# Mixture-of-experts output: accumulate-scatter into a scratch copy, against gather, add and plain scatter into the output itself, with a router fed by un-normalised rows

## The edit

The diff cut to its core (context and repeated parts left out):

```diff
-    xn_dram = nc.dram_tensor("xn_quarters", (TRASH + 4 * P, QD), ...)
-    acc_dram = nc.dram_tensor("out_quarters", (TRASH + 4 * P, QD), ...)
+    xn_dram = nc.dram_tensor("xn_quarters", (TRASH, QD), ...)
+    out_rows = out[0].rearrange("t (q n) -> (t q) n", q=CB)
+    xn_cols = xn_dram.rearrange("(r c q) n -> c r (q n)", c=GW, q=CB)
 # SP
-                                     src[0, ORDER[e]].rearrange("(p k) n -> p k n", p=P)[
-                                         :, 4 * part:4 * part + 4, :])
+                                     src[0, ORDER[e], 512 * part:512 * (part + 1), :].rearrange(
+                                         "(p k) n -> p k n", p=P))
-            sp.wait_ge(xn_out, 8 * NT + 16)
+            sp.wait_ge(xn_out, 8 * NT)
             sp.wait_ge(xn_out1, 8 * NT)
+            fetch(8)
             sp.wait_ge(h2_ps, 2 * NT)
-            fetch(8)
-            for par in range(4):
-                sp.wait_ge(y_in[par], added)
-            for j in range(NT):
-                sp.dma_start(out_cols[QC * j:QC * (j + 1)], acc_dram[T * j:T * (j + 1), :]...)
-            sp.wait_ge(fin_out, 16 * NT)
+            sp.wait_ge(all_out, 1)
 # POOL
-            link(g.iota(tok_id[:], [[P, NT]], base=1, channel_multiplier=1))
+            link(g.iota(tok_id[:], [[QC, NT]], base=1, channel_multiplier=GW))
-                g.dma_start(xn_dram[T * j:T * (j + 1), :]..., xn[:, j, :])
-            g.dma_start(xn_dram[TRASH:TRASH + 4 * P, :]..., xn[:, 0, :])
+                g.dma_start(xn_cols[QC * j:QC * (j + 1)], xn[:, j, :])
             for j in range(NT):
-                g.dma_start(acc_dram[T * j:T * (j + 1), :]..., x2[:, j, :])
-            g.dma_start(acc_dram[TRASH:TRASH + 4 * P, :]..., x2[:, 0, :])
+                g.dma_start(out_cols[QC * j:QC * (j + 1)], x2[:, j, :]).then_inc(acc_in, 16)
             def gather(index, par):
-                    ap=index, axis=0))
+                    ap=index, axis=0), bounds_check=TRASH - 1, oob_is_err=False)
+            def old_rows(par):
+                g.indirect_dma_start(out=rr[par], in_=out_rows, in_offset=IndirectOffsetOnAxis(cur_r[par]),
+                    bounds_check=TRASH - 1, oob_is_err=False).then_inc(r_in[par], 16)
             def scatter(par):
-                g.indirect_dma_start(out=acc_dram, ..., in_=ysb[par], compute_op=ALU.add)
+                g.indirect_dma_start(out=out_rows, ..., in_=ysb[par], bounds_check=TRASH - 1, oob_is_err=False)
-            pool.wait_ge(acc_in, 16 * NT + 16)          # before the first gathers
             for n in range(4):
                 gather(slot_tok[:, n:n + 1], n)
+            pool.wait_ge(acc_in, 16 * NT)               # after them
             with pool.Fori(1, last) as h:               # order per tile
                     fetch_rows(...)
+                    fetch_old(h, i + 2) if i < 2 else fetch_old(h + 1, i - 2)
                     store_rows(h, i)
+            # at the end: wait for the last scatter of each y_in, then all_out for SP
 # ScalarE
-                for k in range(MW):
-                    a.activation(h2T[:, j % 2, k, :], B[RB[j % 2]][:, P * k:P * (k + 1)],
-                                 ACT.Identity, scale=ab2[:, 0, k:k + 1], bias=ab2[:, 1, k:k + 1])
+                a.activation(h2T[:, j % 2, 4 * h:4 * h + 4, :]..., B[XB[j][h]][:, :], ACT.Copy)
-            act.wait_ge(lg_ps, NT)
-            a.activation(rt[:, 0:NT * NE], B[0][:, 0:NT * NE], ACT.Sigmoid)
+            act.wait_ge(logit_in, NT + 1)
+            a.activation(rt[:, 0:NT * NE], rt[:, 256:256 + NT * NE], ACT.Sigmoid)
+            for j in (2, 3):                             # normalise(2), (3) come here from VectorE
+                a.activation(xn[:, j, :]..., x2[:, j, :]..., ACT.Copy, scale=small[:, 24 + j:25 + j])
+            # per tile: old_index copies slot_tok's column to cur_r, after the wait for r_in of 4 tiles back
 # VectorE
+            link(v.tensor_scalar(small[:, 60:61], tok_f[:, 0:1], ...))   # 4 such, token numbers, at the start
-                v.tensor_tensor(ab2[m0:m0 + HD, z, :], B[7][m0:m0 + HD, 0:KD], ffn_row[...], ALU.add)
+                v.tensor_tensor(ab2[:, z, k0:k0 + 4], B[7][:, 0:4], ffn_row[:, z, k0:k0 + 4], ALU.add)
+            link(v.tensor_tensor(rws, rw[:], ab2[:, 1, :]..., ALU.mult))
+            link(v.tensor_reduce(shift_sum, rws..., AX.X, ALU.add))
+            v.tensor_tensor(rws, rw[:], ab2[:, 0, :]..., ALU.mult)
-                for k in range(MW):
-                    v.tensor_scalar(h2T[:, j % 2, MW + k, :], B[RB[j % 2] + 1][...], ab2..., ab2..., ...)
+                v.tensor_copy(h2T[:, j % 2, MW:KD, :]..., B[XB[j][1]][:, :])
+            def logit_rows(j):                           # logits / rms + shift part
+                v.scalar_tensor_tensor(out=rt[:, 256 + NE * j:...], in0=B[LB[j]][...],
+                                       scalar=small[:, 24 + j:25 + j], in1=a1..., op0=ALU.mult, op1=ALU.add)
             def scaled(h, i):
                 v.scalar_tensor_tensor(out=ysb[i], in0=Y_[:, 0:QD], ...)
+                dve.wait_ge(r_in[i], 16 * h + 16)
+                v.tensor_tensor(ysb[i], ysb[i], rr[i], ALU.add)
 # TensorE
-                for k in range(KD):
-                    te.matmul(B[7][HD * (n % 2):HD * (n % 2 + 1), k:k + 1], acct[...m=64, k=8...], ones[:, 0:1])
+                for k in range(4):
+                    te.matmul(B[7][:, k:k + 1], acct[...m=128, k=4...], ones[:, 0:1])
+            def router(j, h):                            # transposes x2 itself, one half at a time
+                pe.wait_ge(x2_ready, 2 * j + h + 1)
+                for k in range(4):
+                    te.transpose(B[XB[j][h]][:, P * k:P * (k + 1)], x2[:, j, :]..., ident[:])
-            router(0); project_out(rest); router(1); logits(0); router(2); logits(1); router(3); logits(2); logits(3)
+            # router(0, 0), router(0, 1) already in step 15 of the attention loop, then after the loop:
+            router(1, 0); router(1, 1); project_out(rest); te.matmul(shift_sum); logits(0); router(2, 0); router(2, 1)
+            logits(1); router(3, 0); logits(2); router(3, 1); logits(3)
```

More of the change, by code:

```diff
@@ L166, in build @@
                  for par in range(4)]
+        cur_r = [nc.alloc_sbuf_tensor_at(f"cur_r{par}", [P, 1], I32, offset=hx_at + 4 * (5440 + 8 * par))
+                 for par in range(4)]
+        rr = [gax[:, QD * i:QD * (i + 1)] for i in range(4)]
         lane4 = sb("lane4", [P, 1])
@@ L531, in _ @@
                         fetch_rows(h + 2, 0)
+                    if i < 2:
+                        fetch_old(h, i + 2)
+                    else:
+                        fetch_old(h + 1, i - 2)
                     store_rows(h, i)
             for i in range(4):
+                if i < 2:
+                    fetch_old(last, i + 2)
                 store_rows(last, i)
+            for i in range(4):
+                landed = pool.snap(16 * last + 16)
+                pool.wait_ge(y_in[i], landed)
+                pool.sem_inc(pool_step, 1)
+            pool.sem_inc(all_out, 1)
         @block.scalar
@@ L772, in _ @@
                 activation(4 * last + i + 1)
+                if i < 1:
+                    old_index(last, i + 3)
                 scatter_index(last, i)
@@ L796, in _ @@
                             ALU.add).then_inc(row_sum_ready, 1)
+            dve.wait_ge(tok_ready, 1)
+            link(v.tensor_scalar(small[:, 60:61], tok_f[:, 0:1], 1.0 / (GR * GW), -0.4375 - 1.0 / (GR * GW), ALU.mult, ALU.add))
+            link(v.tensor_scalar(small[:, 60:61], small[:, 60:61], ROUND / R, None, ALU.add))
+            link(v.tensor_scalar(small[:, 60:61], small[:, 60:61], -ROUND / R, 1.0 - GR * GW, ALU.add, ALU.mult))
+            link(v.tensor_scalar(tok_f[:], tok_f[:], small[:, 60:61], None, ALU.add))
             dve.wait_ge(cols_ps, 1)
@@ L997, in _ @@
             link(v.tensor_tensor(ab2[:, 0, :], ab2[:, 0, :], ffn_row[:, 2, :], ALU.mult))
+            dve.wait_ge(rw_in, 32)
+            link(v.tensor_tensor(rws, rw[:], ab2[:, 1, :].unsqueeze(2).to_broadcast([P, KD, NE]), ALU.mult))
+            link(v.tensor_reduce(shift_sum, rws.rearrange("p k e -> p e k"), AX.X, ALU.add))
+            v.tensor_tensor(rws, rw[:], ab2[:, 0, :].unsqueeze(2).to_broadcast([P, KD, NE]), ALU.mult).then_inc(
+                rws_ready, 1)
             def score(p, z):
@@ L1082, in _ @@
             router_rows(0)
+            router_rows(1)
             residual(2 * NT - 2)
             residual(2 * NT - 1)
+            router_rows(3)
             roots_in(2, 2, 3)
-            normalise(2)
-            router_rows(1)
+            dve.wait_ge(lg_ps, NT - 1)
+            v.tensor_copy(a1[:].rearrange("p k s -> p (k s)"), B[5][:, NT * NE:(NT + 1) * NE]).then_inc(logit_in, 1)
+            dve.wait_ge(logit_in, 1)
+            for j in range(NT - 1):
+                logit_rows(j)
             roots_in(3, 3, 4)
-            normalise(3)
-            router_rows(2)
-            router_rows(3)
```

(2 more changed lines are left out.)

176 lines of the change are left out of this document (104 added, 72 removed).

## What the kernel has to compute

```python
x = x + g_ax * (concat([ya_x, yb_x]) @ w_out)          # x2 in the kernel
hx = rms(x, norm_ffn) * (1 + sc_fx) + sh_fx
aff = sigmoid(hx @ router_w); sel = aff + router_b      # 16 affinities per token
best = argmax over 4 groups of the sum of the group's top-2 sel
idx = top-2 experts of sel inside that group            # both experts lie in one group
gates = affinities of idx, normalised to sum 1
out = sum over e of gates[e] * ((silu(hx @ w1[e]) * (hx @ w3[e])) @ w2[e])
x = x + g_fx * out
```

## The kernel as it stood

| | us |
|---|---|
| median of 3 runs | 688.88 (688.39 to 688.99) |
| the profiled execution's own time | 685.32 |
| its span, first to last instruction | 683.6 |
| TensorE busy / VectorE / ScalarE / POOL | 605.4 / 385.0 / 199.0 / 180.0 |
| mean granted TensorE clock, share of 2.4 GHz | 0.949 |
| moved by DMA | 168.08 MB, 246 GB/s over the span |

### Its profile

How to read it: one execution, slowest core, us unless ns; L and a number is a source line. 1 busy time by engine, 2 the same in 40 slices (tenths; PEclk the granted TensorE clock), 3 DMA queues, 4 the chain that set the end, 5 groups by cost and what they waited for, 6 DMA issues and landing times.

```text
span 683.6 us, 14771 instructions
## 1 busy us (share of the span) xinstructions
PE 605.4 (89%) x5803; PEld 362.8 (53%) x5803; DVE 385.0 (56%) x909; ACT 199.0 (29%) x499; POOL 180.0 (26%) x202
## 2 busy tenths in 40 slices
PE   0799999999999998999999824999999999879981
PEld 0455544455554444555556822667767776635650
DVE  4714995686869874786775472444444444414430
ACT  5312201158796203555465400001000110000000
POOL 4044782000000001000000203454445554424421
PEclk9999999999999999999999557999999999989996
DMA  8989338530305175900007986699999999999974
GB/s 300 387 277 310 124 123 291 201 124 0 123 1 185 53 255 160 253 4 1 1 0 296 424 339 279 240 389 390 390 393 390 387 389 390 387 409 391 394 247 138
DMA packets 52979, 168.08 MB, mean 246 GB/s; under 512 B 4212, under 2 KB 26384, under 8 KB 42688
## 3 DMA queue, kind: packets, MB, share of 16 engines
q1 hardware_dynamic: 41136, 145.78, 55.6%
q0 software_dynamic: 11664, 21.53, 12.2%
q10 hardware_dynamic: 128, 0.04, 0.0%
HBM read 155.53 MB, written 13.12 MB: 247 GB/s over the span
## 4 chain that ended last, share of the span: by engine, by line
PE 69%; DVE 10%; DMA 8%; ACT 4%; issue 4%; SPq 3%; ACTq 0%; POOLq 0%; DVEq 0%
PE bank L1640 18%; PE bank L1446 12%; PE bank L1655 9%; PE bank L1556 7%; DMA ring<-in_exp_w_dram 6%; PE bank L1371 6%; PE bank L1378 4%; SPq L313 3%; PE bank L1533 2%; PE bank L1508 2%; PE bank L1519 2%; DVE acct L868 1%; PE bank L1404 1%; DMA pre<-xn_quarters,slot_tok 1%; ACT hx L553 1%
## 5 line engine op out<-in xcount | busy, mean ns | idle before, releaser
L1446 PE MATMUL bank<-ring,hx 128*128 128x512 f32 x256 | 117.8, 617 | 2.5 <-DVE mix L923 1.9
L1640 PE MATMUL bank<-pre 128*32 128x256 f32 x1248 | 77.1, 392 | 17.7 <-DVE pre L1260 9.6
L1446 PEld LDWEIGHTS bank<-ring,hx 128*128 128x128 f32 x256 | 49.7, 197 | 62.7 <-issue 60.3
L729 ACT ACTIVATE pre<-bank 128x128 f32<-128x128 f32 x44 | 12.2, 277 | 223.8 <-PE bank L1640 198.2
L1260 DVE TENSOR_TENSOR pre<-pre,ab 128x256 f32<-128x256 f32 x44 | 19.2, 437 | 94.6 <-PE bank L1640 83.7
L1640 PE MATMUL bank<-ring,pre 128*32 128x256 f32 x1152 | 68.1, 380 | 3.0 <-issue 1.7
L1640 PEld LDWEIGHTS bank<-pre 128*32 128x32 f32 x1248 | 46.6, 113 | 42.7 <-DVE pre L1260 11.2
L1556 PE MATMUL bank<-ring,mix 128*128 128x512 f32 x128 | 60.7, 594 | 0.0
L1640 PEld LDWEIGHTS bank<-ring,pre 128*32 128x32 f32 x1152 | 43.6, 110 | 23.5 <-issue 4.8
L490 POOL DMA_INDIRECT out_quarters<-pre,cur_s x22 | 35.4, 1610 | 71.2 <-DVE pre L1278 52.8
L490 POOL DMA_INDIRECT out_quarters<-hx,cur_s x22 | 35.7, 1624 | 51.5 <-DVE hx L1278 49.2
(11 more groups left out here) (282 smaller groups left out, 1013.2 us busy)
## 6 DMA issues: line engine op xcount, KB each, us to landing
pre<-in_exp_w_dram SPq DMA_DIRECT2D x28, 1024.0 KB
ring<-in_exp_w_dram SPq DMA_DIRECT2D x24, 1024.0 KB
ring<-in_w_mod_dram SPq DMA_DIRECT2D x16, 1024.0 KB, 5.1
pre<-in_exp_w_dram SPq DMA_DIRECT2D x8, 2048.0 KB
ring<-in_exp_w_dram SPq DMA_DIRECT2D x6, 2048.0 KB
ring<-in_w_in_dram SPq DMA_DIRECT2D x5, 2048.0 KB, 14.1
ring<-in_w_mod_dram SPq DMA_DIRECT2D x4, 2048.0 KB, 18.1
mix<-in_exp_w_dram SPq DMA_DIRECT2D x6, 1024.0 KB
```

The source lines that it names most:

```text
L1446: ins = te.matmul(B[bank][:, :], hxT[:, k, P * j:P * (j + 1)], slot[:, k, :], start=(k == 0), stop=(k == KD - 1))
L1640: ins = te.matmul(H_[R * q:R * (q + 1), 0:2 * P].rearrange("p (w n) -> p w n", w=2), hsT[:, R * k:R * (k + 1)], w[:, k % 4, :, P * q:P * ( ...
```

## Forecast, written ahead of the run

DMA was taken to end the expert stage, with weights late against TensorE's pace. From the 683.6 us span, -10.8 + 1.5 - 8.0 - 1.4 - 3.0 gave 661.9, plus 5.3 to the median: 667 us, range 660 to 678.

## Timing with the edit

New time over old: 0.9674, so faster.

| | before | after |
|---|---|---|
| median, us | 688.93 (688.39 to 689.43) | 665.98 (665.43 to 668.54) |
| profiled execution / its span | 685.32 / 683.6 | 665.8 / 664.0 |
| mean granted TensorE clock | 0.949 | 0.967 |
| TensorE / VectorE / ScalarE / POOL busy | 605.4 / 385.0 / 199.0 / 180.0 | 595.7 / 405.3 / 207.3 / 199.1 |
| moved by DMA, MB | 168.08 | 165.87 |

The ratio is 0.9674, interval 0.9648 to 0.97: 23 us faster. 667 was forecast. Span against span the gain is 19.6 us where the sum said 21.7, and I read where it came from stage by stage.

The account below looks back on a forecast made before the run.

Parts of the forecast that it names:

- up to attention (modulation sums): Before attention: four groups of 16 instructions become 8 of 128 columns each, -0.9 us each; -3.0 us, bounds -1.8 to -3.8.
- attention to first expert matmul (router): Router: TensorE's 0.9 us gap goes and 0.9 us more work precedes the clock drop; -1.4 us, bounds 0 to -5.0.
- expert stage to the last tile's start: Expert stage: less row traffic lets weights arrive in time; -10.8 us, with 1.5 us added back for lumpy weights and small margin.
- last tile's start to the end: Tail: the final copies go, the span ending soon after the last scatter; -8.7 us, of which 8.0 counted for POOL's register waits.
- the cap: Expert stage: TensorE takes over as bound, so only the last tile's 10.8 us lateness counts of 17 us DMA relief.
- the 17 us by which the last weights would come earlier: Expert stage: 0.45 us of DMA saved per tile over some 40 tiles, divided by the shares' sum of 1.045.
- The 6 us of margin: Expert stage: slack of the last weights under TensorE's pace, called small, for which 1.5 us was added back.
- the clock stays up: Router: no half clock from 380 us on, 3.6 us less, 663 us; chance 0.10.
- Partial relief: Expert stage: scatter unpacked or padding moved, 3.1 or 6.9 us of relief, so 673 or 670 us; chance 0.22.
- POOL as the bound: Expert stage: checked transfers issue like the accumulate, 5.7 us a tile on POOL, 15 us more, 681 us; chance 0.07.
- The slower rival: Expert stage: the check sends rows one by one in all three transfers, 25 us more DMA, 702 us; chance 0.07.
- The wait for the old rows: Expert stage: VectorE waits for rows issued two tiles, 10.7 us, ahead; slowest landing 6.29 us, so off the path.

Follow-up runs that it names:

- experiment 2: Kernel before with the accumulate taken off the scatter, sum over experts and residual left out, padding still moved: 674.6 us, ratio 0.9779.
- experiment 1: Kernel before with the bounds check on gather and accumulating scatter, so padding rows are dropped: 681.45 us, ratio 0.9893.
- experiment 6: Kernel after with padding moved to spare rows of an internal accumulator in all three transfers, output not written: 671.75 us, ratio 0.9755.
- Experiments 2 and 3: The second of these is the kernel before without the final copy from scratch to output, output unwritten: 683.3 us, ratio 0.9921.
- experiment 8: Kernel after with weight chunks 9 and 10 behind the first gather: 662.04 us, repeat 662.71; plus SP end waits and earlier memsets: 661.38; that without old-row gather: 667.94.
- experiment 7: Kernel after with normalise of tile 2 back behind attention's end and TensorE waiting for it in the router: 672.08 us, ratio 0.9738.
- experiment 4: Kernel after without the old-row gather and the waits for it, VectorE's addition kept on whatever the buffer holds: 673.33 us, ratio 0.9753.

## Afterwards

### Why the prediction was right, and where it was off

Span against span, -21.7 forecast and -19.6 measured:

| term | forecast | measured |
|---|---|---|
| up to attention (modulation sums) | -3.0 | +0.8 |
| attention to first expert matmul (router) | -1.4 | -4.5 |
| expert stage to the last tile's start | -10.8 + 1.5 | -8.8 |
| last tile's start to the end | -8.0 | -7.0 |

**That 667 fell within 1 us of the median (665.98) is partly luck.** The span was forecast at 661.9 and is 664.0: the stretch up to attention is 3.8 us worse, the tail 1.0 and the expert stage 0.5, and the router 3.1 better. Then the forecast added 5.3 us to get from the span to the median, because before needed that, and after needs 2.0. The two errors have opposite signs. The mechanism that carries the larger part, the expert stage, is no luck.

**The expert stage** went by the mechanism of the forecast. Rows went four to a packet in all three transfers, TensorE became the bound, and the lateness (of the last tile against TensorE's pace) fell from 10.8 to 1.0. The Trainium skill (DMA: Bandwidth & Descriptors, SWDGE vs HWDGE vs iDMA) gives a packet as 4096 B or less, preferably; the gathers (experiment 2: 1790 of 4 KB, none of 1 KB) and the plain scatter follow that, and the accumulating scatter is an exception to it, with or without padding. **One term was mis-sized and the cap hid it**: the 17 us by which the last weights would come earlier. From the issue of chunk 11 to the last weights it took 224.8 us before and 215.75 after, 9.0 less. Two reasons. The tile cost 12.3 engine-us, not 11.2. And I took each saved engine-us as one for the weights, while experiment 1 gave 6.1 us for 10.5. The shares had summed to 1.04 with 1 KB packets and sum to 1.01 now, which fits accumulating packets that partly run beside others; no run shows that directly. In the kernel after, also, homes that come free late set the last issues, so 9.0 is no measure of what DMA alone could do. The 6 us of margin were about none, which experiment 6 shows: 9 us more of packets cost 6.6 to 7.

**The modulation sums**: the stretch that they were to shorten came out longer. The weight loads of the kernel after (L1477), and for comparison those of before and those of another product of the kernel after (ns min/median/max):

```profile
L1477 PEld LDWEIGHTS bank<-ones,acct x32: 308/329/332, 119.4 to 250.1; 128*128 128x128 f32 x32
```

```profile
L1404 PEld LDWEIGHTS bank<-ones,acct x64: 194/217/218, 117.5 to 247.7; 128*64 128x64 f32 x64
```

```profile
L1434 PEld LDWEIGHTS bank<-small,pre x32: 186/192/192, 31.1 to 53.3; 128*128 128x128 f32 x32
```

Eight steps took 1.64 us in the chain where sixteen took 2.01: -0.37 each, 1.5 in all, not -0.9 and 3.0. I had priced them by eight transposes of 128 columns, 1.09 us, whose loads take 193 ns. A transpose was the wrong neighbour. Among fp32 products, L1434's weights have their columns side by side: a load takes 192 ns and sixteen steps 1.89 us. Those of the modulation sums lie four apart: 329 ns a load, and 1.64 us for eight steps. So the term was too large by 1.5 us. The rest is the clock: the window from 30 to 40 us of the kernel after shows

```profile
30.00:40.00 10.00, 8.48 (x35) 4.35 (x28) 3.58 (x9) 2.67 (x5) 0.00 (x0) 0.67 1.05 387
```

where the kernel before had 1.00. The first projection group took 8.19 us in place of 5.40, +2.8, in code that the change doesn't touch there. It isn't the change's doing. Experiments 2 and 3, which are the kernel before up to the experts, have 0.83 in this window too, and experiment 1 has 1.00; and of the two profiles of one kernel in experiment 8 the first has 0.83 and 7.02 us for this group, the repeat 1.00 and 5.40 us. So the fall comes and goes between executions. What sets it off stays open. Without it the stretch would be 2.0 us shorter than before, where 3.0 was forecast.

**The router** gave more, by the rival "the clock stays up", to which I gave 0.10. From attention's start to the last logit it took 126.3 us before and 120.1 after. In the earlier trace rows the logit groups are 3.23 us; in the kernel after the chain shows

```profile
376.10 1.79 PE bank L1663 x16
...
378.92 1.69 PE bank L1663 x16
...
381.17 1.69 PE bank L1663 x16
...
383.42 2.08 PE bank L1663 x16
...
406.43 6.96 DMA pre<-xn_quarters,slot_tok
```

The clock fell at 384.9, when all logits but the last few were through, and not at 378.0. The forecast of -1.4 is the gap alone plus a little. I had split off the clock as a separate case although the gap that the change closes stands right ahead of the drop; experiment 7 puts the price of the gap at 5 to 6 us, experiment 8's kernels, which keep about half of the gain (123.5 us from attention's start to the last logit), show that closing the gap doesn't secure all of it. Against it, the way from the last logit to the first gather took 21.3 us in place of 20.3 (memsets and logit rows of VectorE), and the first gather landed in 6.96 us rather than 6.29. I said "same 6.29"; chunks 9 and 10 are issued beside it (406.03 and 406.88, the gather at 406.43) as they were before (408.10 and 410.00, the gather at 410.86), and experiment 8 shows that some 4 us of the landing are those chunks.

**The tail** shrank by 7.0 of 8.0. POOL started 0.89 us behind VectorE, the issue took 0.99 us, not 1.3, and the last packet landed 0.9 us behind its end (1.7 before), where the forecast took the 2.15 up to the copy's issue. Against that, 0.99 us passed between VectorE's last transpose and the last w2 matmuls, 0.46 before, and I had no term for it. "Half a microsecond ends the program" was wrong: it is 3.3 us behind the landing, POOL's closing instruction. The faster landing paid for part of it. That the instruction was this short was luck too; with the 8.1 to 10.5 us that it takes in the two-transfer kernels the forecast would have missed by 5 to 7 us, and nothing in my reading of the profile could have told me.

**Rivals.** Partial relief is out for the scatter (no 1 KB packets) and for padding (12.3, not 15.9). POOL as the bound is out: 90.74 us busy of 158. The slower rival, that the check sends rows one by one, is out; it had been the right question, since experiment 1 shows that the check leaves unpacked what was unpacked. The wait for the old rows was covered as argued: the stage without their gather is at most 1.0 us shorter (experiments 4 and 8). So was the addition on VectorE (0.43 us a tile): experiment 4 keeps it and has an expert stage of 231.6 us, against 230.8 in experiment 2, which has none, so 0.8 of 44 x 0.43 = 19 us shows at most. No run takes the modulation sums or the folding of the norm into the router weights by itself: their terms are read from the stages of whole kernels.

### What to carry to other kernels

Where an indirect transfer sends more packets than its rows need, look at what it does beside moving: here the addition by DMA split each 4 KB packet in four, and a gather plus a VectorE addition cost less than it saved. Where a step is priced by a neighbour, take one of the same kind: the modulation sums were products, and the transposes that priced them load faster. Before a gain under a cap is counted, measure how much the removed traffic really held back (here 0.6 of its own time), and keep the urgent small transfer ahead of the large ones in the queue: one wait moved on SP gave 4 us in the median. And look for what the final copy was hiding before you take it away.

### What the runs showed of the hardware that was not expected

- Rows dropped by a bounds check still leave small packets, 628 of 16 B at 11 ns for some 2900 dropped rows of the kernel after (450 to 600 us): a dropped row in a packed transfer costs next to nothing.
- An accumulating scatter goes in packets of 1 KB at about 0.10 us, with or without the check; the plain one in 4 KB at 0.161. POOL issues the first in 1.59 us and the second in 1.02 (1.04 without the check).
- POOL's closing DRAIN took 2.6 to 10.5 us, longer with two indirect transfers a tile (8.1 to 10.5) than with three (2.6 to 3.8).
- In fp32 products, a weight load of 128 columns that lie four apart took 329 ns, side by side 192, and one of 64 columns eight apart 217. In transposes the load of a 128-column block read eight apart took 193.
- The granted clock fell to 1.2 GHz in the router of every kernel, 6.7 us behind the first transpose in the kernel before, 13.9 in experiment 7, 15.6 to 20.2 in those of the changed form without a gap, and within 0.3 us at the same place in two profiles of one kernel. Near 35 us it fell in one profile of a kernel and not in the other.
